# First block's index queries: from plain fp32 products to three passes of split operands

## The diff under test

In both layers of the first block the two chunks of `qi` become chunks that are split: they get pieces like the other projections, ScalarE rounds them after its copies of the two `g1` chunks, VectorE splits them in the last two of its 16 steps, and TensorE multiplies them with `features3`. The index key and the small weights stay plain. No other order is changed.

```diff
 def split_stage(s):
     return ".ffn" in s or s in (...) or s[0:3] == "b1." and s[5:] in (
-        "merge", "branch", "out") + tuple(f"{part}{br}" for part in "qkvg" for br in range(3))
+        "merge", "branch", "out", "qi") + tuple(f"{part}{br}" for part in "qkvg" for br in range(3))
...
                 for j in range(2):
                     c, w = next_chunk()
-                    features(f"{nm}.qi{j}", c, w, 256, plain, SEQ, 2)
+                    features3(f"{nm}.qi{j}", c, rhs, SEQ, 2)
...
                             n = 8 * br + 2 * "qkvg".index(part) + j
-                            if n not in (14, 15, 23):
+                            if n in (14, 15):
+                                round_chunk(chunks_of[f"{nm}.qi"][n - 14])
+                            elif n != 23:
                                 round_chunk(flow[n + 2])
...
                 for n in range(16):
-                    if n < 14:
-                        split_chunk(flow[n + 2])
+                    split_chunk(flow[n + 2] if n < 14 else chunks_of[f"{nm}.qi"][n - 14])
```

## What the kernel has to compute

```python
h = rms_norm(x, gain)
proj = jnp.einsum('bsd,de->bse', h, w_in)
(qa, ka, va, ga, qb, kb_, vb_, gb, qc, kc, vc, gc,
 q_idx, k_idx, w_idx, f_logit, merge_logit) = jnp.split(proj, SPLIT_POINTS, axis=-1)
...
qi = rope_partial(q_idx.reshape(B, S, IDX_HEADS, IDX_DIM), pos)   # index queries: 8 heads of 64
ki = rope_partial(k_idx[:, :, None, :], pos)[:, :, 0, :]          # one index key of 64
wi = w_idx * (IDX_HEADS ** -0.5 * IDX_DIM ** -0.5)
# DSA: score[t,s] = sum_h wi[t,h] relu(qi[t,h] . ki[s]); each query keeps its top 64 causal keys
```

## Baseline

| | |
|---|---|
| median of 3 runs | 2477.62 us (2476.73 to 2482.05) |
| the profiled execution's own time | 2477.98 us |
| its span | 2476.2 us |
| mean granted TensorE clock | 0.994 |
| TensorE busy | 2425.4 us (98%) |
| VectorE busy | 1668.9 us (67%) |
| ScalarE busy | 995.4 us (40%) |

### One profiled run, no edit

The page is one execution under the profiler, slowest core; times in us unless marked ns, Lnnn a source line. Parts: engine busy times, 40 slices in busy tenths (PEclk is TensorE's granted clock), DMA queues, the critical chain, the costliest instruction groups (busy, mean ns, idle before and its releaser), DMA issues.

```text
span 2476.2 us, 38686 instructions
## 1 busy us (share of the span) xinstructions
PE 2425.4 (98%) x15950; PEld 2071.0 (84%) x15950; DVE 1668.9 (67%) x2598; ACT 995.4 (40%) x1493; POOL 51.5 (2%) x73
## 2 busy tenths in 40 slices
PE   9999999999999999999999999999999999999999
PEld 8999999999978888876467888887888887968999
DVE  5689865898777687645764956854957853465654
ACT  5357544366552122252455221225222225366432
POOL 0000000000000000000030000000000000030000
PEclk9999999999999999999989999999999999999999
DMA  6654345643425454403102434432444531502553
GB/s 254 215 188 137 132 154 183 232 154 134 170 104 188 157 190 183 166 35 125 52 15 89 187 136 179 190 113 96 187 143 172 193 115 69 159 18 103 181 190 107
DMA packets 66719, 358.74 MB, mean 145 GB/s; under 512 B 15472, under 2 KB 20720, under 8 KB 30192
## 3 DMA queue, kind: packets, MB, share of 16 engines
q1 hardware_dynamic: 66544, 356.27, 40.0%
HBM read 351.82 MB, written 1.05 MB: 143 GB/s over the span
## 4 chain that ended last, share of the span: by engine, by line
PE 89%; DVE 6%; ACT 3%; issue 1%; POOL 0%; DMA 0%; SPq 0%; DVEq 0%; ACTq 0%; POOLq 0%
PE psum L1249 16%; PE psum L1250 16%; PE psum L1251 16%; PE psum L809 8%; PE psum L846 7%; PE psum L848 6%; PE psum L847 6%; DVE slab L2352 2%; PE psum L924 1%; PE psum L930 1%; PE psum L925 1%; PE psum L1172 1%; PE psum L955 1%; PE psum L957 1%; PE psum L956 1%
## 5 line engine op out<-in xcount | busy, mean ns | idle before, releaser
L1762 ACT ACTIVATE w_hi<-wring 128x1024 fp32r<-128x1024 f32 (+1 forms) x240 | 273.7, 1145 | 531.6 <-PE psum L1251 423.8
L1249 PE MATMUL psum<-h_hi,w_hi 128*128 128x512 f32 (+1 forms) x1280 | 464.4, 363 | 0.7 <-DVE w_lo L2362 0.7
L1250 PE MATMUL psum<-h_lo,w_hi 128*128 128x512 f32 (+1 forms) x1280 | 464.1, 363 | 0.0
L1251 PE MATMUL psum<-h_hi,w_lo 128*128 128x512 f32 (+1 forms) x1280 | 464.0, 363 | 0.0
L2362 DVE TENSOR_TENSOR w_lo<-wring,w_hi 128x1024 fp32r<-128x1024 f32 (+1 forms) x240 | 318.4, 1329 | 152.1 <-ACT w_hi L1762 151.4
L2231 DVE CUSTOM_DVE_ANT_0 products<-wring,cond,prm 128x1024 bf16<-128x1024 f32 x288 | 369.6, 1283 | 10.6 <-DMA wring<-in_w_mod 3.4
L846 PE MATMUL psum<-h_hi,w_hi 128*128 128x256 f32 (+1 forms) x1176 | 353.2, 300 | 2.8 <-DVE ring_lo L2204 2.3
L848 PE MATMUL psum<-h_hi,ring_lo 128*128 128x256 f32 (+1 forms) x1176 | 348.7, 297 | 0.0
L847 PE MATMUL psum<-h_lo,w_hi 128*128 128x256 f32 (+1 forms) x1176 | 348.0, 296 | 0.0
L2204 DVE TENSOR_TENSOR ring_lo<-wring,w_hi 128x1024 fp32r<-128x1024 f32 x208 | 247.1, 1223 | 122.8 <-ACT w_hi L1668 120.4
L1249 PEld LDWEIGHTS psum<-h_hi,w_hi 128*128 128x128 f32 x1280 | 241.6, 189 | 39.3 <-DVE w_lo L2362 1.9
(11 more groups left out here) (216 smaller groups left out, 3539.6 us busy)
## 6 DMA issues: line engine op xcount, KB each, us to landing
wring<-in_w_b_ffn_in SPq DMA_DIRECT2D x80, 1024.0 KB, 6.9
wring<-in_w_mod SPq DMA_DIRECT2D x72, 1024.0 KB, 4.9
wring<-in_w_b_ffn_out SPq DMA_DIRECT2D x64, 704.0 KB, 4.1
wring<-in_w_b_merge SPq DMA_DIRECT2D x24, 1024.0 KB, 4.9
wring<-in_w_b_out SPq DMA_DIRECT2D x16, 1024.0 KB, 4.9
wring<-in_w_b_in SPq DMA_DIRECT2D x16, 1024.0 KB, 5.2
wring<-in_w_b_q SPq DMA_DIRECT2D x12, 1024.0 KB, 5.7
wring<-in_w_b_k SPq DMA_DIRECT2D x12, 1024.0 KB, 4.9
```

Of the source, the lines that this page charges most:

```text
L1249: nc.tensor.matmul(acc, wh[:, k, :], rhs_hi[k], start=(k == 0), stop=False)
L1250: nc.tensor.matmul(acc, wh[:, k, :], rhs_lo[k], start=False, stop=False)
L1251: return nc.tensor.matmul(acc, wl[:, k, :], rhs_hi[k], start=False, stop=(k == n - 1))
L1762: A(part_piece(w_hi, q, i), raw_piece(c, i), ACT.Copy).then_inc(weights_rounded, 1)
```

## Forecast, written ahead of the run

TensorE, busy 98% of the span and 89% of the chain, was taken to bound the kernel. 2477.98 + 15.5 (late `ix` in both layers) + 6.6 (clock) = 2500.1, given as 2500, range 2490 to 2508.

## Timing with the edit

The kernel now needs 0.96% more time.

The changed kernel takes 2503.44 us (median of 4 runs, 2499.65 to 2508.62) where the kernel before, beside it on the same chip, takes 2478.14 (4 runs, 2476.73 to 2482.05): ratio 1.0096, 95% interval 1.0082 to 1.011. It is slower by 25 us; the forecast was 2500.0 in a range of 2490 to 2508. The profiled execution took 2504.19 us, its span is 2502.4 and its mean granted clock 0.990.

The account below looks back on a forecast made before the run.

Parts of the forecast that it names:

- The products: Index queries on TensorE: three passes in place of plain products, 13.81 to 11.34, 2.47 us less a layer, 4.94 in both.
- The first wait: TensorE, free at 110.04, waits 1.8 us for the first `qi` piece to be rounded and split, until 111.8.
- VectorE's order: `qi` splits ahead of modulations: B ends at 129.35, `misc` lands at 133.2, TensorE idle 9.2 us, key 8.5 late each layer.
- only the first wait: Rival: modulation chunks don't hold up `misc`, TensorE loses just 1.8 us for the split; 2476.6, no change; chance 0.05.
- From there to the scores: Index key to `ix` and first score: at full clock `ix` 7.0 late in first layer, 8.5 in second, 15.5 us together.
- The clock: After the wait for `misc`, TensorE's granted clock falls to 0.50 for a few us: 3.3 a layer, 6.6 in both.
- the 7.0 there: First layer, `ix` products: at full clock they come at 153.0, 7.0 us late.
- the loss behind the key that I had added: Clock term behind `misc`: half of the first layer's 1.57 us, added to 2.5 to make 3.3 a layer.
- the rival without the clock: `misc` late as forecast, but the clock is back when work comes: 2493.5; chance 0.12.
- the long fall: Rival: clock stays low through index key, small products and into `q2`, up to 8.4 us a layer, 2510; chance 0.08.
- What comes later: Attention and later stages behind the index scores: nothing absorbs the delay; later gain and later loss both put at nothing.

Follow-up runs that it names:

- The two pairs of runs under one order of chunks: Split against plain products: plan `qi`, A, `qi`, B, C, 2478.56 against 2485.12 us; one modulation chunk moved behind `q2`, 2487.65 against 2495.29 us.
- The interleaved run: Changed kernel with the `qi` splits placed among VectorE's modulation operations, same work: 2484.26 us, ratio 1.0021 to the kernel before.
- the held one: Kernel before, plain index queries, VectorE waiting ahead of its modulation operations until the second `qi` chunk has landed: 2497.21 us, ratio 1.0074.
- the filled wait: Changed kernel with 36 unread identity products a layer on TensorE while it waits for the key's weights: 2497.99 us, ratio 1.0071 to the kernel before.
- the five repaired orders with split products: Changed kernel with splits among modulations, 2484.26 us; `qi`, A, `qi`, B, C, 2478.56; that with split first, 2478.14, or copy first, 2477.77; modulation chunk behind `q2`, 2487.65.
- the plain reordered run: Kernel before, plain products, with chunk plan `qi`, A, `qi`, B, C in place of A, `qi`, `qi`, B, C: 2485.12 us, ratio 1.0024.

## Afterwards

### Why the prediction was right, step by step

**The products.** Forecast -2.47 a layer. The queries take 11.43 where they took 13.81: -2.38, as said. The two pairs of runs under one order of chunks show 6.6 and 7.6 us for both layers and not 4.9. What is over is of the size of the slow small products in the plain runs (the pair of rows 128.56 and 132.87 above is 2.5 us over 3.64 and 1.54), but no run separates it.

**The first wait.** Forecast 1.8 us at 110, for the split; measured 1.81, and 1.71 in the second layer. The profile names another engine, but the split is what ends the wait, as shown above. The second chunk's splits were ready in time, as said.

**VectorE's order.** This was the step that decides. Modulations from 118.65, measured 118.88; B's end 129.35, measured 129.58; `misc` issued at 129.4, measured 129.61; landed at 133.2, measured 133.4; TensorE idle 9.2, measured 8.62 and 9.04. The interleaved run takes this step back with the same work, the held one makes it without the products; each moves most of the loss. The forecast's other reading, "only the first wait", fails at its own condition: B was read by 129.58 and not by 120.

**From there to the scores.** Forecast: 8.5 us late at each key, measured 8.73 in the first layer and 8.96 more in the second (481.64 - 461.81 - 10.87). VectorE fitted in, as said: the first score still waited 4.10 us for ScalarE's copy of an index product. But from `ix` to that score the forecast took 3.15 us as before, and the first layer measured 4.34, for the wait of ScalarE that the result shows. The forecast looked at VectorE there and not at what stands ahead of ScalarE's copy. In the second layer it is 3.15.

**The clock.** Forecast 6.6 us in both layers, less the 1.57 that the kernel before loses in the first and that was counted into the 7.0 there: 5.0 net. Measured from key to first score: 26.62 against 24.48 in the first layer and 25.41 against 22.91 in the second, 2.1 + 2.5 = 4.6. That these agree is in part luck. The key costs 2.5 us more in each layer (6.13 and 6.11 against 3.62); the 1.57 behind `misc` is not there after, but neither is the loss behind the key that I had added. So the clock's own part is 5.0 where 6.6 was forecast, 3.4 net, and the other 1.2 is the wait of ScalarE in the first layer, which was forecast at nothing. The clock came back inside the key's stretch (0.59 on average, then 1.00), so it was neither the rival without the clock nor the long fall. By the rule cited from the Trainium skill, page "TensorE: Matmul & The Clock Gate", section "Why this matters for your kernels", the key should start at the slow clock after the gap; this trace agrees (0.50 until 138.30), and the filled wait, with the key at 3.62, shows that the gap is the cause.

**What comes later.** Forecast nothing; 3.9 us of the profiled span. The clock fell at other places in the two records (for 3.4 us at 646.9 and 6.8 at 711.8 after, at 689.0 for 3.4 before). By the sum used for the held run it costs 13.3 us behind the index stages after and 11.5 before, so 1.8 of the 3.9. The runs of the changed kernel spread over 9 us, and the granted clock goes with them: 0.991 in the one of 2499.65, 0.988 in the one of 2508.62. The rest of this term is open. By the stages the forecast was 22.1 against 22.3, a sum in which the waits came out 0.7 larger (17.7 against 17.0), the clock 1.6 smaller and ScalarE's wait 1.2 larger; the 3.4 us between the forecast and the median are no more than this remainder.

### What to carry to other kernels

Before an engine gets more work in an in-order stream, list what stands behind the new work there and what that releases: here 4.7 us of splits a layer cost 25 in all, because the modulation reads behind them free the ring slot for which the next transfer waits. Waiting for data is dearer than the work: VectorE sat idle 5.55 and 3.26 us ahead of its splits with other work ready, and taking that work first gave back about 20 us without changing a product. A faster form of a product is worth its few microseconds only if every engine that must prepare its operands reaches them in time; the five repaired orders with split products ended between 2478 and 2488, most of them with a wait left at another engine, and none beat the kernel before by more than can be measured.

### What was not expected of the hardware

The clock also falls with TensorE at work all the time: in the plain reordered run, which has no wait above 0.22 us in this stage, the 32 products of 16 columns and the rotations behind them ran at 0.69 on average, and `q2` began at 0.50:

```profile
128.56:135.50 6.94, 6.94 (x37) 5.34 (x36) 5.31 (x6) 4.48 (x6) 0.00 (x0) 0.69 0.96 358
135.50:138.00 2.50, 2.50 (x12) 2.41 (x11) 2.33 (x7) 1.43 (x2) 0.00 (x0) 0.50 0.67 282
```

The kernel before shows a shorter fall behind the same small products (0.53 from 133.62 to 136.17), and the forecast had counted it; that it is longer in another order of the chunks was not expected. So an order without waits does not have to be a fast one: that run is 0.24% slower than the kernel before. And the same wait was put down to VectorE in one profile and to ScalarE in the next of the same kernel (1.82 and 1.15 us, the two ending within 0.1 us of each other): where two engines finish together, the name in the profile does not tell which one counts; the waits in the kernel's text do, or moving each of the two.
